# Cross attention: row loads issued two tiles ahead, on seven and five buffers

### What does this kernel compute?

```python
def memory_cross_attention(h, m, w_q, w_kv, q_qk_g, k_qk_g, w_o):
    q = rms_norm((h @ w_q).reshape(B, S, CROSS_HEADS, CROSS_HEAD_DIM), q_qk_g)
    kv = m @ w_kv                     # k and v of 256 memory tokens
    ...
    s = jnp.einsum('bshd,bmhd->bhsm', q, k, ...) * (CROSS_HEAD_DIM ** -0.5)
    p = jax.nn.softmax(s, axis=-1).astype(v.dtype)
    o = jnp.einsum('bhsm,bmhd->bshd', p, v).reshape(B, S, D_MODEL)
    return o @ w_o

def reference(...):
    ...
        hc = rms_norm(x, cross_norm_g[l])
        m = rms_norm(mem, mem_norm_g[l])
        x = x + memory_cross_attention(hc, m, ...)      # D_MODEL 1024, 4 heads of 256
        hm = rms_norm(x, moe_norm_g[l])
        x = x + hierarchical_moe(hm, ...)               # 32 experts, top 2 of one group
```

### What does the change do?

`x3t` gets seven buffers and `x3b` five, with their semaphores. At tile 0 the loads of tiles 0, 1 and 2 are issued, and at stage 0 of tile t the loads of tile t+2. The load of tile n into `x3t` waits for the readers and the store of tile n-7, which is tile t-5 as before; the load into `x3b` waits for the transposes of tile n-5, which is tile t-3 as before. Everything else about `x3t` and `x3b` is the index of the buffer.

```diff
-                x1t, xb, hcT = p3("x3t", [128, 1024], F32, 5), p3("x3b", [128, 1024], BF16, 3), p3("hcT", [128, 8, 128], BF16, 3)
+                x1t, xb, hcT = p3("x3t", [128, 1024], F32, 7), p3("x3b", [128, 1024], BF16, 5), p3("hcT", [128, 8, 128], BF16, 3)
...
                         if st == 0:
-                            if t >= 5:
-                                sp.wait_ge(*hmb(t - 4))
-                                sp.wait_ge(*B.full(("c", t - 5, "hB")))
-                                sp.wait_ge(*d_x2[t % 5](16 * (t // 5)))
-                            sp.dma_start(out=x1t[t % 5][:], in_=x1_d[rows(t), :]).then_inc(*d_x1[t % 5].up(16))
+                            for n in (0, 1, 2) if t == 0 else (t + 2,):
+                                if n >= NT:
+                                    continue
+                                if n >= 7:
+                                    sp.wait_ge(*hmb(n - 6))
+                                    sp.wait_ge(*B.full(("c", n - 7, "hB")))
+                                    sp.wait_ge(*d_x2[n % 7](16 * (n // 7)))
+                                sp.dma_start(out=x1t[n % 7][:], in_=x1_d[rows(n), :]).then_inc(*d_x1[n % 7].up(16))
...
                         if st == 1:
-                            pe.wait_ge(*d_xb[t % 3](16 * (t // 3 + 1)))
+                            pe.wait_ge(*d_xb[b](16 * (t // 5 + 1)))
...
                         if st == 0:
-                            if t >= 3:
-                                pool.wait_ge(*B.full(("c", t - 3, "hcT")))
-                            pool.dma_start(out=xb[t % 3][:], in_=x1_d[rows(t), :]).then_inc(*d_xb[t % 3].up(16))
+                            for n in (0, 1, 2) if t == 0 else (t + 2,):
+                                if n >= NT:
+                                    continue
+                                if n >= 5:
+                                    pool.wait_ge(*B.full(("c", n - 5, "hcT")))
+                                pool.dma_start(out=xb[n % 5][:], in_=x1_d[rows(n), :]).then_inc(*d_xb[n % 5].up(16))
```

More of the change, by code:

```diff
@@ L1346, in phase3 @@
                 CSCALE = 256.0 ** -0.5
-                d_x1, d_x2, d_hm = sigs.new("x1_in", 5), sigs.new("x2_out", 5), sigs.soft("hm_out", 10)
-                d_xb = sigs.soft("x1b_in", 3)
+                d_x1, d_x2, d_hm = sigs.new("x1_in", 7), sigs.new("x2_out", 7), sigs.soft("hm_out", 10)
+                d_xb = sigs.soft("x1b_in", 5)
                 ss1, ms1, qsq, qms, qrs, rt_w = (sigs.new(n) for n in ("x1_sq", "x1_ms", "qc_sq", "qc_ms", "qc_rstd", "router_w"))
@@ L1369, in p3_sp @@
                         if st == 0:
-                            if t >= 5:
-                                sp.wait_ge(*hmb(t - 4))
-                                sp.wait_ge(*B.full(("c", t - 5, "hB")))
-                                sp.wait_ge(*d_x2[t % 5](16 * (t // 5)))
-                            sp.dma_start(out=x1t[t % 5][:], in_=x1_d[rows(t), :]).then_inc(*d_x1[t % 5].up(16))
+                            for n in (0, 1, 2) if t == 0 else (t + 2,):
[6 more added lines that the diff above has]
+                                sp.dma_start(out=x1t[n % 7][:], in_=x1_d[rows(n), :]).then_inc(*d_x1[n % 7].up(16))
                 def p3_act():
                     for t, st in order:
-                        b, s3 = t % 5, sm3[t % 5]
+                        b, b7, s3 = t % 5, t % 7, sm3[t % 5]
                         if st == 0:
-                            act.wait_ge(*d_x1[b](16 * (t // 5 + 1)))
+                            act.wait_ge(*d_x1[b7](16 * (t // 7 + 1)))
                             act.wait_ge(*ss1.all())
@@ L1384, in p3_act @@
                                 act.wait_ge(*ms1(t - 4))
-                            act.activation(out=junkA[:], in_=x1t[b][:], func=AF.Square, accum_out=s3[:, 0:1]).then_inc(*ss1.up())
+                            act.activation(out=junkA[:], in_=x1t[b7][:], func=AF.Square, accum_out=s3[:, 0:1]).then_inc(*ss1.up())
                         elif st == 2:
@@ L1415, in p3_act @@
                             act.wait_ge(*B.empty(("c", t, "o", 1)))
-                            act.dma_start(out=out_d[rows(t), :], in_=x1t[b][:]).then_inc(*d_x2[b].up(16))
+                            act.dma_start(out=out_d[rows(t), :], in_=x1t[b7][:]).then_inc(*d_x2[b7].up(16))
                         elif st == 9:
@@ L1421, in p3_act @@
                                 act.wait_ge(*ms2(t - 4))
-                            act.activation(out=junkA[:], in_=x1t[b][:], func=AF.Square, accum_out=s3[:, 20:21]).then_inc(*ss2.up())
+                            act.activation(out=junkA[:], in_=x1t[b7][:], func=AF.Square, accum_out=s3[:, 20:21]).then_inc(*ss2.up())
                             key = ("c", t, "hB")
@@ L1437, in p3_pe @@
                     for t, st in order:
-                        b = t % 5
+                        b, b7 = t % 5, t % 7
                         def evacuated(*key):
@@ L1449, in p3_pe @@
                             for c in range(8):
-                                mm = pe.transpose(out=pv[:, c, :], in_=xb[t % 3][:, c * 128:(c + 1) * 128], identity=ident_bf[:])
+                                mm = pe.transpose(out=pv[:, c, :], in_=xb[b][:, c * 128:(c + 1) * 128], identity=ident_bf[:])
                             mm.then_inc(*B.fills(key))
@@ L1508, in p3_pe @@
                                 for c in range(4):
-                                    mm = pe.transpose(out=B[key][:, c * 128:(c + 1) * 128], in_=x1t[b][:, (half + c) * 128:(half + c + 1) * 128], identity=ident_f[:])
+                                    mm = pe.transpose(out=B[key][:, c * 128:(c + 1) * 128], in_=x1t[b7][:, (half + c) * 128:(half + c + 1) * 128], identity=ident_f[:])
                                 mm.then_inc(*B.fills(key))
@@ L1640, in p3_dve @@
                                 dve.wait_ge(*B.full(key))
-                                dve.tensor_tensor(out=x1t[b][:, hh * 512:(hh + 1) * 512], in0=B[key][:], in1=x1t[b][:, hh * 512:(hh + 1) * 512],
+                                dve.tensor_tensor(out=x1t[b7][:, hh * 512:(hh + 1) * 512], in0=B[key][:], in1=x1t[b7][:, hh * 512:(hh + 1) * 512],
                                                   op=ALU.add).then_inc(*B.empties(key))
@@ L1658, in p3_dve @@
                                 dve.wait_ge(*d_hm[t % 10](32 * (t // 10)))
-                            dve.scalar_tensor_tensor(out=hm_b[t % 10][:], in0=x1t[b][:], scalar=s3[:, 21:22], in1=mg[:], op0=ALU.mult, op1=ALU.mult).then_inc(*hmb.up())
+                            dve.scalar_tensor_tensor(out=hm_b[t % 10][:], in0=x1t[b7][:], scalar=s3[:, 21:22], in1=mg[:], op0=ALU.mult, op1=ALU.mult).then_inc(*hmb.up())
                         elif st == 20:
```

### What does the profiler show before the change?

How to read it: one execution, slowest core, us unless ns; L and a number is a source line. 1 busy time by engine, 2 the same in 40 slices (tenths; PEclk the granted TensorE clock), 3 DMA queues, 4 the chain that set the end, 5 groups by cost and what they waited for, 6 DMA issues and landing times.

```text
span 2646.9 us, 45787 instructions; the slowest of 8 cores (2604.6 to 2646.9 us)
## 1 busy us (share of the span) xinstructions
PE 1805.2 (68%) x12390; PEld 1052.7 (40%) x12561; DVE 1115.4 (42%) x3258; ACT 1164.0 (44%) x2571; POOL 849.4 (32%) x962
## 2 busy tenths in 40 slices
PE   1277777777659999999577877876826787876000
PEld 0133333343335555566244554554613444433000
DVE  3466666666653221111145454554532332222334
ACT  1255565555535667778143444343313344443000
POOL 2355656565520000000012222132214444443332
PEclk9698988898879999999788887887867889988555
DMA  8744343444268544422436645744527888886999
GB/s 223 207 95 97 96 101 97 100 98 99 55 193 210 137 109 122 100 68 67 101 80 138 139 105 120 152 106 106 133 79 244 291 284 281 286 299 230 319 324 311
DMA packets 142467, 423.47 MB, mean 160 GB/s; under 512 B 27144, under 2 KB 52360, under 8 KB 136720
## 3 DMA queue, kind: packets, MB, share of 16 engines
q0 software_dynamic: 61760, 196.69, 33.0%
q1 hardware_dynamic: 66640, 173.51, 19.5%
q10 hardware_dynamic: 13824, 50.34, 4.9%
HBM read 463.94 MB, written 185.60 MB: 245 GB/s over the span
## 4 chain that ended last, share of the span: by engine, by line
PE 42%; DMA 21%; DVE 12%; issue 11%; POOL 5%; ACT 5%; SPq 1%; POOLq 1%; DVEq 1%; ACTq 1%; another core or an unknown queue 0%; PEldq 0%
DMA s_xrow<-xs_s,s_xidx 7%; PE bank L1197 5%; PE bank L1222 4%; DMA s_y<-ys_s,s_pos 4%; PE bank L1457 4%; PE bank L651 4%; DMA s_x3b<-x_s 4%; PE bank L1183 4%; PE bank L1900 4%; PE bank L1184 4%; PE bank L1502 3%; PE bank L1915 2%; PE bank L1518 2%; DMA tab_s<-s_tb_m 1%; DMA out<-s_xo 1%
## 5 line engine op out<-in xcount | busy, mean ns | idle before, releaser
L1234 ACT ACTIVATE s_PTt<-bank,s_rsk 128x512 bf16<-128x512 f32 (+1 forms) x576 | 354.1, 651 | 154.7 <-DVE s_x2t L1283 79.6
L651 PE MATMUL bank<-s_w_all,s_xT 128*128 128x512 bf16 (+1 forms) x1248 | 318.8, 412 | 29.4 <-ACT s_xT L739 19.8
L1197 PE MATMUL bank<-s_Vaug,s_PTt 128*128 128x129 bf16 x2112 | 220.7, 221 | 25.6 <-ACT s_PTt L1234 25.3
L1183 PE MATMUL bank<-s_QT,s_KTn 128*128 128x512 bf16 (+1 forms) x576 | 209.4, 364 | 19.6 <-DVE s_KTr L1059 19.5
L1197 PEld LDWEIGHTS bank<-s_Vaug,s_PTt 128*128 128x128 bf16 x2112 | 162.6, 98 | 146.4 <-issue 42.2
L1900 PE MATMUL bank<-s_wall,s_XsT 128*128 128x512 bf16 x768 | 211.1, 424 | 3.3 <-ACT s_XsT L1926 3.3
L651 PEld LDWEIGHTS bank<-s_w_all,s_xT 128*128 128x128 bf16 x1280 | 131.4, 106 | 203.1 <-issue 99.1
L1998 DVE TENSOR_TENSOR s_hid<-bank,s_sa 128x256 bf16<-128x256 f32 x96 | 40.8, 425 | 307.7 <-ACT s_sa L1931 274.2
L1926 ACT COPY s_XsT<-bank 128x1024 bf16<-128x1024 bf16 x96 | 97.3, 1013 | 143.0 <-PE bank L1892 125.9
L1845 POOL DMA_INDIRECT s_wall<-ewb_all,s_widx x96 | 96.5, 1006 | 195.9 <-PE bank L1915 179.3
L1457 PE MATMUL bank<-s_cw_q,s_hcT 128*128 128x512 bf16 x487 | 139.0, 443 | 19.2 <-DVE s_hcT L1609 8.9
(11 more groups left out here) (338 smaller groups left out, 3980.9 us busy)
## 6 DMA issues: line engine op xcount, KB each, us to landing
ys_s<-s_yt SPq DMA_DIRECT2D x96, 512.0 KB
s_xt<-x SPq DMA_DIRECT2D x32, 512.0 KB, 3.3
ewb_all<-ew_g POOLq DMA_DIRECT2D x32, 512.0 KB, 7.5
ewb_all<-ew_u POOLq DMA_DIRECT2D x32, 512.0 KB, 7.3
ewb_all<-ew_d POOLq DMA_DIRECT2D x32, 512.0 KB, 7.5
s_x2t<-x SPq DMA_DIRECT2D x32, 512.0 KB, 5.9
x_s<-s_x2t ACTq DMA_DIRECT2D x32, 512.0 KB, 7.5
s_x3t<-x_s SPq DMA_DIRECT2D x32, 512.0 KB, 9.6
```

Source lines behind the costliest of these rows:

```text
L651: mm = pe.matmul(B[key][:, 0:n], lhsT=xT[b][:, c, :], rhs=w_all[:, c, a:a + n], start=(c == 0), stop=(c == 7))
L1183: pe.matmul(sv, lhsT=KTn[:, h, ks], rhs=q[:, r0:4, h, :], start=True, stop=False)
L1197: mm = pe.matmul(B[key][:, 0:129], lhsT=pt[:, (s - r0) * 128:(s - r0 + 1) * 128], rhs=Vaug[:, j, h, :], start=(j == 0), stop=(j == 4 * i + s))
L1234: act.activation(out=PTt[m % 4][:, 0:n], in_=B[key][:, 0:n], func=AF.Exp, scale=rsk[:, j, h:h + 1]).then_inc(*B.empties(key))
```

### How fast was the old version?

| | |
|---|---|
| time, median of 3 runs | 2664.99 us (2659.88 to 2745.29) |
| profiled execution | 2648.49 us, span of its slowest core 2646.9 us |
| spans of the cores | 2604.6 to 2646.9 us, granted clock 0.852 to 0.860 |
| busy, share of the span | PE 68%, ACT 44%, DVE 42%, POOL 32% |
| the stage's window | about 1310 to 1940 us of the span |
| chain that ended last, `x3b` loads | 4% of the span |

### Did it help?

The kernel now needs 1.3% less time.

The time went from 2662.43 us to 2626.44 us (medians of four runs each); the ratio is 0.9866, 95% interval 0.9839 to 0.9894, so the change is worth 28 to 43 us. On another chip (the fifth experiment) the same kernel gave 0.9904, interval 0.9859 to 0.9949, or 26 us. Taken together the gain is about 30 us, 1.1 to 1.2%.

The account below looks back on a forecast made before the run. The prediction took TensorE to set the pace where the change acts, busy 128.5 of 160 us. Of 41 us of removable waits it counted 28 as gained, less 1 at the start: 27 net, about 2662 to 2635 us, range 2612 to 2660.

Parts of the forecast that it names:

- The way, the stage and the mechanism: Attention stage: earlier bf16 loads remove TensorE's waits where each new set of five tiles begins; 41.1 us can be removed.
- The gain of 27 us: Whole kernel: 28 us gained less 1 us at the start, from about 2662 to 2635 us.
- Nearly all of the waiting on the load vanishes: Starts of sets of five tiles: nearly all of TensorE's 41 us of waiting on the bf16 load goes.
- the load's landing as 1599.40 us: Start of a set: the bf16 load takes 13 us to be there, 1586.44 to 1599.40.
- two rounds of lead: Third tile of a set: its load has two rounds instead of one with the change.
- Only a part of it is gained, 28 of 41 us, since VectorE's routing would be waited for next: Gaps between sets: where VectorE's routing falls on the gap, only part is gained; 28 of 41 us in all.
- the gap that the prediction read: TensorE's 5.41 us wait ending at 1599.64; VectorE's copy ended at 1597.43, so only 2.2 us is gain.
- The clock: a term that the prediction put at nothing: TensorE in the attention stage: the prediction's sum has no term for the granted clock.
- At the start, two more f32 loads cost 1 us: Stage start: two more 512 KB loads add 6 us of traffic, little of it waited for; 1 us taken off.
- the row with three waits on the f32 load: ScalarE in the attention stage: its 51.1 us wait is the turn of the stages and stays.
- The size was taken from the slowest core: TensorE's bf16 waits: 59.9 us in 12 places, less the 18.8 us first fill, leaves 41.1 us removable.

Follow-up runs that it names:

- the fifth experiment: The full change once more, beside the kernel before on another chip; ratio 0.9904 (0.9859 to 0.9949).

### Why was the prediction right, and where its terms were off?

The prediction was 2635 us with a range of 2612 to 2660; 2626.44 us was measured on one chip and a ratio of 0.9904 on another, which is 26 us. The way, the stage and the mechanism were right. The gain of 27 us that it forecast lies just outside the interval of the first comparison (28 to 43 us) and inside that of the second. Several of its steps were off, in both directions, and that they come out near the measured gain is in part luck.

**The main cause.** Tiles enter the cross attention in sets of five, and at the start of a set TensorE waited for the bf16 rows of the new tiles. Their load was issued one round ahead of its use, on GpSimd's queue directly behind a weight conversion that writes 512 KB. These waits beyond the first fill were 32.4 us per core on average, 24.8 to 41.1 by core; with the load issued two tiles ahead they are 0.0. With these early bf16 loads alone the ratio was 0.9906; with everything else of the change but these loads at their old place it was 0.9979, and 37.0 us of the waits were there. With the old loads and the conversions moved four stages forward it was 0.9880, and the load took 4.4 us instead of 10.0 (median of one core). That last run took traffic away as well as a neighbour in the queue: the DMA engines' share at the entry of the second set fell from 1.01 to 0.62 of their time, and the f32 loads in another queue became faster too, 5.9 us instead of 8.3 (medians of the same core). Which of the two made the bf16 load late is not shown.

**Nearly all of the waiting on the load vanishes: right.** 0.0 us left beyond the first fill on every core. Two details of this step do not hold as written. It gives the load's landing as 1599.40 us, which none of its rows has; they show only that TensorE's transposes began at 1599.64, so that the load took 13.2 us at most. And it gives the third tile of a set two rounds of lead, where the kernel's order gives three: its load is issued in the round in which the first tile of the set enters, and used three rounds later. With one tile of lead, where such a load does have two rounds, 9.3 us of waits were left, so the third round seems to be needed.

**Only a part of it is gained, 28 of 41 us, since VectorE's routing would be waited for next: right in kind, incomplete as a sum.** In the gap that the prediction read, it expected TensorE to be held by the copy behind the routing, with 2.2 of the 5.41 us gained and so 3.2 us left. On the same core and in the same gap TensorE now stops 1.94 us for the choice itself, which the prediction did not name, and 0.93 us for that copy, 2.87 us in all. Over the stage the waits on the choice rose from 8.9 to 17.6 us per core: 1.24 to 2.18 us at each of seven groups, and 5.95 us at the last one, which stood there before as well. But the waits on VectorE's normed queries rose too, by 5.0 us, so that TensorE's idle time in the stage fell by 17.6 us in all, little more than half of the 32.4.

**The clock: a term that the prediction put at nothing.** The stage became 25.4 us shorter, 24.4 us of it where the sets begin, and that is 8 us more than the idle time gives. TensorE was busy for 474.9 us instead of 482.4, with the same products, at a mean granted clock of 0.861 instead of 0.850. It goes with the waits: with the bf16 loads alone ahead TensorE was busy for 474.0 us at 0.863, with everything but these loads for 480.9 us at 0.853. In the gap read above the stop of 5.41 us was followed by a clock of 0.50 (1.2 GHz) for 4.4 us, and eight transposes took 1.01 us; without the stop they take 0.61 us at a clock of 1.00 (2.4 GHz). A lower clock follows there too, 0.52 for 6 us behind the new, shorter stops, but over the stage there is less of it. So the waits cost more than their own length. The prediction's 28 of 41 us, two thirds, stands against 25.4 of 32.4 us, three quarters, by a sum that had more waiting saved and no clock in it. No run takes the routing or the clock away by itself; this account is read from the traces.

**At the start, two more f32 loads cost 1 us: wrong in sign.** The first of them go out ahead of 1.7 MB of tables and weights, and that is a gain. On core 4 before, ScalarE waited 14.23 us for the f32 rows of tile 1, which had been issued behind those tables, and TensorE 6.50 us for the copy in line behind it:

```profile
1333.31 1.06 ACT L1385 ACTIVATE s_junk3a<-s_x3t 128x1024 bf16<-128x1024 f32 x1 [14.23 <-DMA s_x3t<-x_s]
...
1335.96 5.93 PE L1457 MATMUL bank<-s_cw_q,s_hcT 128*128 128x512 bf16 x15 [6.50 <-DVE s_hcT L1609]
```

On the same core after, it is 1.06 and 1.05 us:

```profile
1313.84 1.06 ACT L1388 ACTIVATE s_junk3a<-s_x3t 128x1024 bf16<-128x1024 f32 x1 [1.06 <-DMA s_x3t<-x_s]
...
1326.62 3.61 PE L1460 MATMUL bank<-s_cw_q,s_hcT 128*128 128x512 bf16 x15 [1.05 <-DVE s_hcT L1612]
```

The prediction had the row with three waits on the f32 load in view and explained only the longest. With the f32 loads ahead and the bf16 loads at their own tile the store of tile 0 comes 61.7 us after the first bf16 load, against 64.7 us before; with the bf16 loads alone ahead it is 66.7 us, and with both 63.0 us. So the f32 loads gain 3 to 5 us here, the bf16 loads cost about 2, and 1.7 us are gained where 1 us of loss was forecast. These are means of one execution each, and within one the cores differ by 3.5 to 6.5 us.

**The size was taken from the slowest core.** That was the right core for this metric, but its 41.1 us are also the most of the eight. With the full change on the other chip the mean over the cores fell by 22 us, the slowest core by 28: the distance from the mean to the slowest core went from 25.7 to 19.9 us (spans of the cores), and waits that differ from core to core by 16 us are gone. That the one comes from the other was not tested by itself.

**The f32 half of the change** was given no term of its own in the gaps, and has none: with five f32 buffers ScalarE's waits on these loads rise to 32.8 us per core, and the gaps are the same within 1 us.

### What carries over to other kernels?

A load that an engine issues between its other instructions goes out where it stands in the program, and buffers alone do not bring it forward; move the issue, and look at what is issued just ahead of it and fills the queue or the DMA engines, since moving that away can be the same cure and takes no memory. At the start of a stage, issue the first rows ahead of the tables that are needed only stages later. When a wait is taken off the engine that sets the pace, read in the trace what would end the same idle time next, and read the granted clock behind the wait as well: here other waits took back nearly half of the saved waiting, and a higher clock gave back another 7.5 us.

### What did the runs show of the hardware?

The converting load of 128 rows (512 KB of f32 read, 256 KB of bf16 written) took 4.0 to 4.4 us from issue to landing, by core, at the median with the conversions moved away, and 7.6 to 10.0 us with the conversions as they were, up to 16.1 us (cores 0 to 3; the traces show the landing of a part of the loads). A conversion reads 1 MB of f32 and writes 512 KB. In the full change the load is no faster, 10.2 to 12.2 us on cores 4 to 6; it is only no longer waited for. With the conversions moved the f32 loads of SyncE's queue became faster as well, 5.7 to 5.9 us instead of 7.7 to 8.5, while the DMA share at the second set's entry fell from about 1.00 to 0.60 to 0.68 (cores 0 to 3): a transfer in one queue was slower while another queue's filled the engines.

TensorE's granted clock fell behind long stops: 0.50 for 4.4 us after a stop of 5.41 us, with eight transposes in 1.01 us, against 1.00 and 0.61 us where the stop was gone. Over the stage it rose from 0.850 to 0.861 with the waits gone, and the same products took 474.9 instead of 482.4 us. In the 15.4 us window around the second set's entry it is 1.00 before and after, its upper level of 2.4 GHz, with TensorE busy for 10.29 us of it before and 15.24 us after.
